# Mixing stage: the odd heads hold their two chunks in swapped halves of the partitions

### What does this kernel compute?

```python
S = (S * w_t[:, :, None, :]
     + sa[..., None] * (kk_t * a_t)[:, :, None, :]      # sa = S @ -kk_t
     + v_t[..., None] * k_t[:, :, None, :])
y_t = einsum('bhvk,bhk->bhv', S, r_t)
```

### Which lines change?

For the odd heads the two chunks of a tile change places: chunk 0 lies in partitions 64 to 127 and chunk 1 in 0 to 63. The swap is made where the shared tile is loaded (DMA), in the products for decay, a and the gate, and is undone when the result is gated. The products of one chunk then lie in two quarters of the array. The state loses its empty blocks (128x256 for each of two buffers), X is split into V (values) and K (state), and U, X and D of a chunk are copied from 128 partitions by 256 columns in place of 64 by 512.

```diff
+def turned_halves():
+    even, odd = slice(0, HD), slice(HD, P)
+    first, second = slice(0, C), slice(C, P)
+    return [(even, slice(0, P), slice(0, P)), (odd, second, first), (odd, first, second)]
...
+    held = lambda h, c: CHUNK[c ^ (h % 2)]
+    in_bank = lambda h, c: slice((c * WT + h // 2) * HD, (c * WT + h // 2 + 1) * HD)
+    of_chunk = lambda c: slice(c * WT * HD, (c + 1) * WT * HD)
+    by_pair = lambda a: a.rearrange("p (j n) -> p j n", j=WT)
...
-        xn, u = sb("r_xn", [P, W]), sb("r_u", [P, W])
-        st = sb("r_state", [P, 2, WT, P])
+        xn, u = sb("r_xn", [P, 2, WT, HD]), sb("r_u", [P, 2, WT, HD])
+        st = sb("r_state", [P, 2, WT, HD])
...
-        TURN = [("S0", 1), ("A1a", 2), ("S1", 1), ("A3c", 1), ("A3d", 1), ("A1c", 2), ("W2", 1), ("X0", 0), ("A3z", 1),
+        TURN = [("S0", 1), ("A1a", 2), ("S1", 1), ("A3c", 1), ("A3d", 1), ("A1c", 2), ("W2", 1), ("V0", 0), ("K0", 0), ("A3z", 1),
                 *side("La", "w0", "p0", "p1", "ad0"), *inv("g0", "g1"), ("U0", 0), *side("w1"),
                 ("A1b", 2), ("A1t", 2), *inv("t0", "t1"), ("D0", 0), *side("w2", "Nb"), ("A1u", 2), *side("p2", "p3"),
-                ("A1d", 2), *inv("g2", "g3"), ("A2a", 2), ("A2m", 2), *side("p4", "w3", "LW"), ("A2s", 2), ("A3x", 2),
-                ("X1", 0), *inv("t2", "t3"), ("U1", 0), ("A2f", 2), *side("ad1"), ("I0", 2), *inv("g4", "g5"),
+                ("A1d", 2), *inv("g2", "g3"), ("A2a", 2), ("A2m", 2), ("V1", 0), *side("p4"), ("K1", 0), *side("w3", "LW"), ("A2s", 2), ("A3x", 2),
+                 *inv("t2", "t3"), ("U1", 0), ("A2f", 2), *side("ad1"), ("I0", 2), *inv("g4", "g5"),
...
-                    lo, mid = (0, RT - 1) if i >= OT0 else (WT, RT - 3)
-                    sp.dma_start(pt[:, lo:mid, :], dr["prw"][lo * P:mid * P, tile].rearrange("(m p) n -> p m n", p=P)
-                                 ).then_inc(p_loaded.sem, 16)
+                    lo = 0 if i >= OT0 else WT
+                    rows = dr["prw"][lo * P:(RT - 3) * P, tile].rearrange("(m p) n -> p m n", p=P)
+                    for heads, at, tokens in turned_halves():
+                        sp.dma_start(pt[heads, lo:RT - 3, at], rows[heads, :, tokens]).then_inc(p_loaded.sem, 16)
                     if i >= OT0:
+                        sp.dma_start(pt[:, RT - 3:RT - 1, :], dr["prw"][(RT - 3) * P:(RT - 1) * P, tile].rearrange(
+                            "(m p) n -> p m n", p=P)).then_inc(p_loaded.sem, 16)
                         sp.dma_start(pt[0:RLAST, RT - 1, :], dr["prw"][(RT - 1) * P:RW, tile]
                                      ).then_inc(p_loaded.sem, 16)
                     else:
-                        sp.dma_start(pt[:, RT - 3, :], dr["prw"][(RT - 3) * P:(RT - 2) * P, tile]
-                                     ).then_inc(p_loaded.sem, 16)
+                        for half in CHUNK:
+                            sp.dma_start(pt[half, RT - 3, :], dr["prw"][(RT - 3) * P:(RT - 2) * P, tile][half]
+                                         ).then_inc(p_loaded.sem, 16)
...
-                            zw = pe.matmul(bk[2][:, j * P:(j + 1) * P], wud[:, j * P:(j + 1) * P], th[:, :],
-                                           start=True, stop=True)
-                            za = pe.matmul(bk[3][:, j * P:(j + 1) * P], wua[LORA:P, j * P:(j + 1) * P],
-                                           pt[LORA:P, RT - 3, :], start=True, stop=True)
-                            if j == WT - 1:
-                                zw.then_inc(zw_done.sem, 1)
-                                za.then_inc(za_done.sem, 1)
+                            for c in range(2):
+                                for q in range(2):
+                                    h = slice((2 * j + q) * HD, (2 * j + q + 1) * HD)
+                                    at = slice(j * P + held(q, c).start, j * P + held(q, c).stop)
+                                    zw = pe.matmul(bk[2][CHUNK[q], at], wud[:, h], th[:, CHUNK[c]], start=True, stop=True)
+                                    za = pe.matmul(bk[3][CHUNK[q], at], wua[LORA:P, h], pt[LORA:P, RT - 3, CHUNK[c]],
+                                                   start=True, stop=True)
+                        zw.then_inc(zw_done.sem, 1)
+                        za.then_inc(za_done.sem, 1)
...
-                        pe.matmul(bk[3][:, :], sg[:, 0, :], wug0[:, :], start=True, stop=False)
-                        pe.matmul(bk[3][:, :], sg[0:GLORA - P, 1, :], wug1[:, :], start=False,
-                                  stop=True).then_inc(g_done.sem, 1)
+                        of = lambda a, q: a.rearrange("p (j q n) -> p j q n", j=WT, q=2)[:, :, q, :]
+                        for q, at, tokens in ((0, slice(0, P), slice(0, P)), (1, CHUNK[1], CHUNK[0]), (1, CHUNK[0], CHUNK[1])):
+                            pe.matmul(of(bk[3][at, :], q), sg[:, 0, tokens], of(wug0[:, :], q), start=(q == 0), stop=False,
+                                      skip_group_check=True)
+                            mm = pe.matmul(of(bk[3][at, :], q), sg[0:GLORA - P, 1, tokens], of(wug1[:, :], q), start=False,
+                                           stop=True, skip_group_check=True)
+                        mm.then_inc(g_done.sem, 1)
...
-                    c = int(step[1]) if step[0] in "XUD" else 0
-                    rows = slice(C * c, C * c + C)
-                    if step[0] == "X":
+                    c = int(step[1]) if step[0] in "VKUD" else 0
+                    if step[0] == "V":
                         if i == c == 0:
                             pe.wait_ge(init_done, 1)
                         pe.wait_ge(tw_upd.sem, tw_upd.this(i, NINV))
                         pe.wait_ge(dst_taken.sem, dst_taken.this(i, 1) if c else dst_taken.last(i, 2))
                         for h in range(NH):
-                            pe.matmul(bk[0][rows, h * HD:(h + 1) * HD], sc[p][rows, h, 2, :],
-                                      v_t[p][rows, h * HD:(h + 1) * HD], start=(h == 0), stop=False,
-                                      skip_group_check=True)
+                            at = held(h, c)
+                            mm = pe.matmul(bk[0][at, in_bank(h, c)], sc[p][at, h, 2, :], v_t[p][at, h * HD:(h + 1) * HD],
+                                           start=(h < 2), stop=False, skip_group_check=True)
+                        if c:
+                            mm.then_inc(av_done.sem, 1)
+                    elif step[0] == "K":
                         pe.wait_ge(st_ready.sem, st_ready.this(i, 1) if c else st_ready.last(i, 2))
-                        for j in range(WT):
-                            mm = pe.matmul(bk[0][rows, j * P:(j + 1) * P], kr[p][:, j, 0, rows], st[:, c, j, :],
-                                           start=False, stop=(j == WT - 1), skip_group_check=True)
+                        if c:
+                            pe.wait_ge(av_done.sem, av_done.this(i, 1))
+                        for h in range(NH):
+                            q, at = CHUNK[h % 2], held(h, c)
+                            mm = pe.matmul(bk[0][at, in_bank(h, c)], kr[p][q, h // 2, 0, at], st[q, c, h // 2, :],
+                                           start=False, stop=(h >= NH - 2), skip_group_check=True)
                         mm.then_inc(x_done.sem, 1)
                         if c == 0 and i >= OT0:
                             pe.wait_ge(y_ready.sem, y_ready.last(i - OT0, 1))
                             if i < NT - 1:
                                 pe.wait_ge(tr_ready.sem, tr_ready.this(i + 1, 2))
-                        for j in range(WT if i >= OT0 else 0):
-                            pe.matmul(bk[3][rows, j * P:(j + 1) * P], kr[p][:, j, 1, rows], st[:, c, j, :],
-                                      start=(j == 0), stop=False, skip_group_check=True)
+                        for h in range(NH if i >= OT0 else 0):
+                            q, at = CHUNK[h % 2], held(h, c)
+                            pe.matmul(bk[3][at, h * HD:(h + 1) * HD], kr[p][q, h // 2, 1, at], st[q, c, h // 2, :],
+                                      start=(c == 0 and h < 2), stop=False, skip_group_check=True)
                     elif step[0] == "U":
                         pe.wait_ge(x_ready.sem, x_ready.this(i, c + 1))
                         for h in range(NH):
-                            mm = pe.matmul(bk[0][rows, h * HD:(h + 1) * HD], wm[p][rows, h, :],
-                                           xn[rows, h * HD:(h + 1) * HD], start=True, stop=True)
+                            at = held(h, c)
+                            mm = pe.matmul(bk[0][at, in_bank(h, c)], wm[p][at, h, :], xn[at, c, h // 2, :],
+                                           start=True, stop=True)
                         mm.then_inc(u_done.sem, 1)
                     elif step[0] == "D":
                         pe.wait_ge(u_ready.sem, u_ready.this(i, c + 1))
                         for j in range(WT):
```

(97 more changed lines are left out.)

### Where does the old version spend its time?

The page is one execution under the profiler, slowest core; times in us unless marked ns, Lnnn a source line. Parts: engine busy times, 40 slices in busy tenths (PEclk is TensorE's granted clock), DMA queues, the critical chain, the costliest instruction groups (busy, mean ns, idle before and its releaser), DMA issues. The chain is left out here.

```text
span 1407.7 us, 34747 instructions; the slowest of 8 cores (1391.7 to 1407.7 us)
## 1 busy us (share of the span) xinstructions
PE 1264.8 (90%) x14387; PEld 1108.2 (79%) x14387; DVE 818.4 (58%) x1482; ACT 574.2 (41%) x1352; POOL 290.8 (21%) x336
## 2 busy tenths in 40 slices
PE   3399999996799999999999999999857897899997
PEld 2399999996588888888888887777636786799996
DVE  4644333211477777776666666676566884655554
ACT  1265455422444344443333333242215883454442
POOL 3522621000333333222211111220220420000000
PEclk9999999998899999997999999999888998899999
DMA  6587436511555544431644444423369983365550
GB/s 188 174 217 243 153 128 192 187 45 33 173 161 170 174 141 124 129 119 58 232 142 142 142 142 152 151 78 139 122 140 246 214 203 124 119 204 185 180 180 30
DMA packets 164003, 213.84 MB, mean 152 GB/s; under 512 B 10172, under 2 KB 134102, under 8 KB 162166
## 3 DMA queue, kind: packets, MB, share of 16 engines
q1 hardware_dynamic: 163846, 211.63, 49.9%
HBM read 163.53 MB, written 48.07 MB: 150 GB/s over the span
## 5 line engine op out<-in xcount | busy, mean ns | idle before, releaser
L512 PE MATMUL p_m<-p_uth,p_whi 128*128 128x256 f32 (+3 forms) x688 | 198.7, 289 | 13.6 <-DVE p_utl L620 13.1
L512 PE MATMUL p_m<-p_utl,p_whi 128*128 128x256 f32 (+3 forms) x688 | 197.7, 287 | 0.0
L512 PE MATMUL p_m<-p_uth,p_wlo 128*128 128x256 f32 (+3 forms) x688 | 197.4, 287 | 0.0
L1273 PE MATMUL r_b<-f_whi,f_uth 128*128 128x512 f32 x288 | 131.4, 456 | 16.8 <-DMA f_utl<-scratch_ul 12.3
L512 PEld LDWEIGHTS p_m<-p_uth,p_whi 128*128 128x128 f32 (+2 forms) x688 | 124.2, 181 | 16.1 <-DVE p_utl L620 13.2
L512 PEld LDWEIGHTS p_m<-p_uth,p_wlo 128*128 128x128 f32 (+2 forms) x688 | 124.3, 181 | 2.2
L512 PEld LDWEIGHTS p_m<-p_utl,p_whi 128*128 128x128 f32 (+2 forms) x688 | 124.2, 181 | 2.2
L1385 ACT COPY r_gt<-r_b 128x256 f32<-128x256 f32 x160 | 57.6, 377 | 149.2 <-PE r_b L1189 145.3
L1274 PE MATMUL r_b<-f_wlo,f_uth 128*128 128x512 f32 x288 | 116.3, 404 | 0.0
L1275 PE MATMUL r_b<-f_whi,f_utl 128*128 128x512 f32 x288 | 116.2, 404 | 0.0
L1189 PE MATMUL r_b<-r_tm,r_sc 64*64 64x64 f32 x2560 | 99.9, 224 | 13.8 <-DVE r_wm L1548 8.0
(11 more groups left out here) (310 smaller groups left out, 3037.7 us busy)
## 6 DMA issues: line engine op xcount, KB each, us to landing
m_raw<-in_w_mlp SPq DMA_DIRECT2D x32, 1024.0 KB, 6.1
f_uth<-scratch_uh SPq DMA_DIRECT2D x36, 512.0 KB, 5.2
f_utl<-scratch_ul SPq DMA_DIRECT2D x36, 512.0 KB, 5.8
r_adas<-in_w_ada SPq DMA_DIRECT2D x16, 1024.0 KB
adarow<-in_w_in SPq DMA_DIRECT2D x30, 512.0 KB, 6.7
scratch_prw<-p_stage SPq DMA_DIRECT2D x77, 128.0 KB, 2.1
p_xs<-in_x SPq DMA_DIRECT2D x8, 1024.0 KB, 6.7
scratch_uh<-p_uth SPq DMA_DIRECT2D x8, 1024.0 KB, 9.8
```

Source lines behind the costliest of these rows:

```text
L512: mm = pe.matmul(out, w(wp, k), by_tile(up)[:, blocks, k, :], start=(k == 0 and a == 0), stop=(k == KT - 1 and a == 2), skip_group_check=True)
L1273: pe.matmul(fbk[:, :], uth[:, b, k, :], whi[:, k, :], start=(k == 0), stop=False)
```

### What were the times without the change?

| | before |
|---|---|
| time, median of 3 runs | 1408.96 us (1403.78 to 1409.55) |
| the profiled execution: its time | 1410.68 us |
| its span, slowest core (the 8 cores) | 1407.7 us (1391.7 to 1407.7) |
| TensorE matmul busy | 1264.8 us (90%) |
| TensorE weight load busy | 1108.2 us (79%) |
| VectorE busy | 818.4 us (58%) |
| ScalarE busy | 574.2 us (41%) |
| GpSimd busy | 290.8 us (21%) |
| mean granted TensorE clock, slowest core | 0.959 |
| U's products, one quarter (L1236) | 512 records from 416.4 to 1010.6 us |

### What was predicted before the run?

The prediction took TensorE to set the length of the mixing stage's loop turn, some 36 us. Saving 50 us, less 10 us of new waits and 4 us around weight changes, gave 36 us: 1,373 us, between 1,360 and 1,392.

### What happened to the run time?

New time over old: 0.9929, so faster.

| | before | after |
|---|---|---|
| time, median of 21 runs | 1407.35 us | 1398.59 us |
| the profiled execution: its time | 1410.68 us | 1400.05 us |
| its span, slowest core (the 8 cores) | 1407.7 us (1391.7 to 1407.7) | 1398.3 us (1371.5 to 1398.3) |
| TensorE matmul busy | 1264.8 us | 1215.5 us |
| VectorE busy | 818.4 us | 778.3 us |

The ratio is 0.9929, with a 95% interval of 0.991 to 0.9948: shorter by 0.7%, where 36 us (2.5%) were forecast. The difference is clear of noise, but it is under 2% and so counts as "the same", to which the forecast gave a chance of 0.04. Four of the changed kernel's 21 runs were lengthened on one die by a low clock in the records; the ratio leaves such runs out, the medians do not.

What follows compares the result with a forecast made beforehand.

Steps and rivals of the forecast that it cites:

- The up-products become 64 quarter records; I count that as nothing: Mixing stage: up-products of decay and a as 64 quarter records, about 1.10 us against 1.09 us; change counted as nothing.
- TensorE's saving: Mixing loop: V, U and state product over two quarters save 0.53 + 0.53 + 0.51 us a chunk, 50 us in 16 turns.
- New waits, 10 us, and 4 us around the weight changes: Mixing loop: shorter fillers and VectorE's negation of chunk 1 cost 0.6 us a turn; two VectorE-bound turns gain little.
- The clock as the way to end slower: More short TensorE idle times lower the granted clock; five more 10 us falls give 1,424 us; slower had chance 0.03.
- The smaller packets of the shared tile have room: Loading the shared tile in smaller DMA packets was said to have room; no cost entered the sum.

### Why was the prediction wrong?

The forecast was 1,373 us, 36 us saved; 1398.59 us was measured, and the mixing stage became 10.7 us shorter (mean of the cores), 25.3 us less than forecast. The main cause: TensorE stood still for want of instructions, 15.6 us a core in the stage for 0.2 before, and its clock lost 22.5 us for 14.6. Most of it came with the up-products of decay and a, which were cut into four times as many matmuls.

- **"The up-products become 64 quarter records; I count that as nothing": the step that failed.** They cost nothing in the array, but they are four times as many instructions at the densest place of the turn: from the first product of U of chunk 0 to the end of the up-products 80 records in 1.40 us, where the kernel before had 32 in 2.12 us. There and just behind, while bulk transfers filled the DMA engines, TensorE stood still without waiting for any engine, each stop ending 1.2 to 1.8 us after a packet of instructions had landed. The granted clock, which falls to 0.50 behind a long stop, lost 22.5 us for 14.6. With the up-products alone put back to 128 columns (the odd heads' decay and a then belong to the other chunk) the stops were 3.3 us, the clock's loss 15.0 us, the stage 13.7 us shorter, and the kernel took 1387.99 us, ratio 0.9847 (0.9795 to 0.9899) for 0.9929 (0.991 to 0.9948). So this term, put at nothing, is worth 13.7 of the 25.3 us; stops and clock together took 15.4 + 7.9 = 23.3 us.
- **TensorE's saving, forecast 50 us for V, U and the state product in two quarters: 51.2 us, close, in part by luck.** V takes 0.52 us for 1.07. TensorE's busy time in the stage at full clock fell from 630.1 to 578.9 us. But 4.6 us of that came from the quartered up-products, which were put at nothing: with these in 128 columns it was 583.5 us. V, U and the state product gave the other 46.6 us.
- **"New waits, 10 us, and 4 us around the weight changes": 17.2 us in all (7.5 + 7.4 + 2.3), right in kind, 3.2 us too small.** The waits of TensorE for r_wm, the inverse that VectorE transposes, came to 0.6 to 1.1 us in each of the third to the fourteenth turn, 16.8 us in all for 9.3. A part hung on the order: VectorE waited for the state product of chunk 1 while another operation stood behind it. With these two exchanged the wait for r_wm fell to 8.0 us, the stage by 7.9 us, and the ratio was 0.9889 (0.9847 to 0.9931). The wait for r_tm, another tile of the inversion that VectorE writes, 12.5 us for 5.1, sits in the turn of a change of FoX weights (the ninth: 3.0 us for 1.7) and in the last two turns (6.6 for 1.9); no run took it away.
- **The clock as the way to end slower: it did fall more, but not where I priced it.** I priced falls behind short idle times between steps. The new falls stood mostly at the stops of 2 to 7 us, in the second and the fourth turn (on one core a stop of 4.65 us, and then 10.2 us at 0.50). The fifth and sixth turns, with 1.1 to 2.0 us of short idle times each, kept 1.00 on all cores.
- **"The smaller packets of the shared tile have room": nothing speaks against it.** With that tile loaded in whole rows the stops stayed at 13.6 us and the ratio was 0.991 (0.9881 to 0.9939), beside 0.9929 (0.991 to 0.9948) for the change.

The sum with measured terms: -51.2 + 15.4 + 7.9 + 17.2 = -10.7 us. With both edits, the up-products in 128 columns and the state product of chunk 1 late, the ratio was 0.974 (0.9691 to 0.9789), a gain of 2.6%. That this is near the 2.5% of the forecast is in part chance, and it is no working form of the change, as the odd heads' decay and a belong to the other chunk. Of the two edits only the order on VectorE keeps the values right.

### What carries over to other kernels?

Splitting a matmul into quarters can leave its time in the array as it is and still cost, here 13.7 us of the stage. Count the instructions a microsecond over the densest few microseconds of the engine, and look at what the DMA queues carry just then. Where a change takes slack away from a busy engine, look in the trace after it for "issue", idle time in which the engine waited for nothing that the profile shows, and for a packet on the instruction queue just ahead of their ends. When a busy engine gets shorter, check at each of its waits which operation on the other engine could go ahead of the one that waits.

### What did the runs show of the hardware?

- TensorE can stand still in straight code without waiting for any engine: stops of up to 7.1 us in the changed kernel, all 74 of over 0.3 us ended 1.2 to 1.8 us after the end of a 16 KB packet of the instruction queue. That it waits for its instructions is the reading of these times.
- The stops stand where records are dense and the DMA engines full: 13.8 of 15.5 us a core begin in the quartered up-products or within 6 us behind them, and 14.3 us stand behind packets with a DMA share of 0.8 or more in the 3 us ahead. With 1 MB a turn less to move they fell from 15.6 to 10.8 us, and with 48 records a turn less at the same traffic to 3.3 us. No run took all traffic away.
- The two sources of density did not add: 3.3 us without the quartered up-products, 5.8 us with them alone, 15.6 us with both. Why they did not is open: where the blocks of instructions begin was not read or varied.
- At the end of the 4.65 us stop the granted clock fell to 0.50 for 10.2 us. The Trainium skill, "TensorE: Matmul & The Clock Gate", Part 1, states that the pulses let through out of every 8 are 4 or 8 in the gate's records and never a number between. The profiled executions here agree, with 0.50 and 1.00 alone.
